# Normed x in pieces at block A of the mixers, and the mixers' steps in a new order

## What was changed

`pieces` cuts block A at every mixer into three pieces instead of two, tiles 0 to 1, 2 to 3 and 4 to 7; block B and the feed-forward blocks keep two. `normed`, `turn_x`, `x_high` and `x_low` work by piece, the semaphore counts follow from the number of pieces, and the piece of tiles 2 to 3 is turned into the bank `m.tr[0]`. All four mixers' lists of steps are in a new order on TensorE, ScalarE and VectorE, and a few steps on GpSimd. The lists below are cut to the stretches where normed x is made and used; the other parts of `mix1` and `mix2` are reordered in the same manner, without a step added or left out.

```diff
+def pieces(e, t):
+    if STAGES[e][0] != "ffn" and t == 0:
+        return (0, 2), (2, 4), (4, 8)
+    return (0, 4), (4, 8)
+def turned_at(m, e, t, n):
+    lo, hi = pieces(e, t)[n]
+    bank = m.tr[0] if lo == 2 else m.acc[t][lo // 4]
+    return bank[:, 0:(hi - lo) * P]
...
-    def turn_x(e, t, half):
+    def turn_x(e, t, n):
+        lo, hi = pieces(e, t)[n]
         if kind != "ffn":
-            pe.wait_ge(*s.xn_ready[t].at(2 * mixer_turn(e) + half + 1))
+            pe.wait_ge(*s.xn_ready[t].at(normed_count(e, t, n)))
...
-        for i in range(4):
-            k = 4 * half + i
-            p = pe.transpose(m.acc[t][half][:, i * P:(i + 1) * P], source[:, t, k * P:(k + 1) * P], ident)
+        for k in range(lo, hi):
+            p = pe.transpose(turned_at(m, e, t, n)[:, (k - lo) * P:(k - lo + 1) * P], source[:, t, k * P:(k + 1) * P], ident)
...
 # mix1, TensorE
         turn_x(e, 0, 0)
+        turn_x(e, 0, 1)
         turn_hidden(f, LAST, 1)
-        turn_x(e, 0, 1)
         zdt_part(0, 0)
         down(f, LAST, 1, 0)
         down(f, LAST, 1, 1)
+        turn_x(e, 0, 2)
+        zdt_part(0, 1)
         vu_part(0, 0)
-        zdt_part(0, 1)
         zdt_part(0, 2)
+        zdt_part(0, 3)
         vu_part(0, 1)
-        zdt_part(0, 3)
+        turn_x(e, 1, 0)
         vu_part(0, 2)
-        turn_x(e, 1, 0)
         turn_x(e, 1, 1)
...
 # mix2, TensorE
         gate_up(f, LAST, 0, 0)
+        gate_up(f, LAST, 0, 1)
+        gate_up(f, LAST, 0, 2)
         gate_up(f, LAST, 1, 0)
-        down(f, LAST - 1, 1, 0)
-        gate_up(f, LAST, 0, 1)
-        down(f, LAST - 1, 1, 1)
-        gate_up(f, LAST, 0, 2)
         gate_up(f, LAST, 0, 3)
         gate_up(f, LAST, 1, 1)
         turn_hidden(f, LAST, 0)
         gate_up(f, LAST, 1, 2)
         gate_up(f, LAST, 1, 3)
         down(f, LAST, 0, 0)
+        down(f, LAST, 0, 1)
         turn_hidden(f, LAST, 1)
-        down(f, LAST, 0, 1)
+        down(f, LAST - 1, 1, 0)
+        down(f, LAST - 1, 1, 1)
+        turn_x(e, 0, 0)
         down(f, LAST, 1, 0)
+        turn_x(e, 0, 1)
         down(f, LAST, 1, 1)
-        turn_x(e, 0, 0)
-        turn_x(e, 0, 1)
+        turn_x(e, 0, 2)
         lat_part(0, 0)
         lat_part(0, 1)
+        lat_part(0, 2)
         turn_x(e, 1, 0)
+        lat_part(0, 3)
         turn_x(e, 1, 1)
-        lat_part(0, 2)
-        lat_part(0, 3)
...
         up_queries(1, 1)
         turn_queries(0)
+        rq_part(1, 0)
+        up_keys(1)
         rq_part(1, 1)
+        turn_keys(0)
+        rq_part(0, 3)
+        rq_part(1, 2)
         rv_part(0, 0)
         rv_part(0, 1)
-        rq_part(1, 2)
-        turn_keys(0)
         rq_part(1, 3)
+        rv_part(0, 2)
+        rv_part(1, 0)
+        turn_rotary(0, 1)
+        rv_part(0, 3)
+        rv_part(1, 1)
         turn_queries(1)
...
 # VectorE, both kinds of mixer
-    def normed(e, t, half):
-        cols = slice(512 * half, 512 * half + 512)
+    def normed(e, t, n):
+        lo, hi = pieces(e, t)[n]
+        cols = slice(lo * P, hi * P)
...
 # mix2, VectorE
+        hidden(f, LAST, 0)
+        split(1)
+        hidden_low(f, LAST, 0)
         split(1)
         hidden_low(f, LAST - 1, 1)
-        split(1)
-        split(1)
-        split(1)
-        hidden(f, LAST, 0)
-        split(1)
-        hidden_low(f, LAST, 0)
         split(1)
+        update(e, 0, 0)
         hidden(f, LAST, 1)
-        split(1)
-        update(e, 0, 0)
+        gains()
+        update(e, 0, 1)
         hidden_low(f, LAST, 1)
-        update(e, 0, 1)
         x_mean(e, 0)
-        update(e, 1, 0)
         normed(e, 0, 0)
         normed(e, 0, 1)
+        normed(e, 0, 2)
+        split(1)
+        x_low(e, 0, 0)
+        update(e, 1, 0)
```

More of the change, by code:

```diff
@@ L69, in mixer_turn, with piece_count, normed_count, piece_of @@
     return sum(k != "ffn" for k, _ in STAGES[:e])
+def pieces(e, t):
+    if STAGES[e][0] != "ffn" and t == 0:
+        return (0, 2), (2, 4), (4, 8)
+    return (0, 4), (4, 8)
+def piece_count(e, t, i):
+    return sum(len(pieces(n, t)) for n in range(e)) + i + 1
+def normed_count(e, t, i):
+    return sum(len(pieces(n, t)) for n in range(e) if STAGES[n][0] != "ffn") + i + 1
+def piece_of(e, t, q):
+    return [lo for lo, _ in pieces(e, t)].index(2 * q) if 2 * q in [lo for lo, _ in pieces(e, t)] else None
+def turned_at(m, e, t, n):
+    lo, hi = pieces(e, t)[n]
+    bank = m.tr[0] if lo == 2 else m.acc[t][lo // 4]
+    return bank[:, 0:(hi - lo) * P]
 def unit_widths():
@@ L402, in release @@
         s.freed[u] = signal.at(signal.raised)
-    def turn_x(e, t, half):
+    def turn_x(e, t, n):
         kind = STAGES[e][0]
+        lo, hi = pieces(e, t)[n]
         if kind != "ffn":
-            pe.wait_ge(*s.xn_ready[t].at(2 * mixer_turn(e) + half + 1))
+            pe.wait_ge(*s.xn_ready[t].at(normed_count(e, t, n)))
         elif e:
-            pe.wait_ge(*s.x_ready[t].at(2 * (e - 1) + half + 1))
-        elif t and half == 0:
+            pe.wait_ge(*s.x_ready[t].at(2 * (e - 1) + n + 1))
+        elif t and n == 0:
             pe.wait_ge(s.x_b_loaded, 16)
         source = m.x if kind == "ffn" else m.mg
-        for i in range(4):
-            k = 4 * half + i
-            p = pe.transpose(m.acc[t][half][:, i * P:(i + 1) * P], source[:, t, k * P:(k + 1) * P], ident)
+        for k in range(lo, hi):
+            p = pe.transpose(turned_at(m, e, t, n)[:, (k - lo) * P:(k - lo + 1) * P], source[:, t, k * P:(k + 1) * P], ident)
         p.then_inc(*s.x_turned[t].up())
@@ L424, in gate_up @@
             pe.wait_ge(*s.hid_done[t].at(11 * f + j))
-        if j == 0 and q % 2 == 0:
-            pe.wait_ge(*s.x_split[t].at(2 * e + q // 2 + 1))
+        if j == 0 and piece_of(e, t, q) is not None:
+            pe.wait_ge(*s.x_split[t].at(piece_count(e, t, piece_of(e, t, q))))
         if t == 0 or j in (0, LAST):
@@ L464, in part @@
         u = u0 + q
-        if first and q % 2 == 0:
-            pe.wait_ge(*s.x_split[t].at(2 * e + q // 2 + 1))
+        if first and piece_of(e, t, q) is not None:
+            pe.wait_ge(*s.x_split[t].at(piece_count(e, t, piece_of(e, t, q))))
         pe.wait_ge(*s.low_done.at(u + 1))
@@ L785, in mix1 @@
         vu_part(1, 0)
-        vu_part(1, 1)
         zdt_part(1, 2)
         zdt_part(1, 3)
+        vu_part(1, 1)
         vu_part(1, 2)
+        vu_part(0, 3)
+        vu_part(1, 3)
+        gate(0)
         gate(1)
-        gate(0)
+        decay_sums()
         conv_tile(0)
-        vu_part(1, 3)
-        decay_sums()
         gate(2)
@@ L798, in mix1 @@
         conv_tile(4)
+        lru_gates()
         conv_tile(3)
-        lru_gates()
-        conv_tile(5)
+        spatial(1)
         conv_tile(6)
         spatial(0)
-        conv_tile(7)
-        spatial(1)
+        turn_spatial(1)
+        conv_tile(5)
         turn_spatial(0)
         conv_tile(8)
-        turn_spatial(1)
+        conv_tile(7)
+        output(1, 0)
+        chunk_scores()
         conv_tile(9)
-        chunk_scores()
-        output(1, 0)
+        output(0, 0)
         output(1, 1)
-        output(0, 0)
         turn_inputs(0)
@@ L818, in mix1 @@
         output(0, 2)
+        chunk_state()
+        output(0, 3)
+        from_state()
         chunk_outputs(1)
-        chunk_state()
         output(1, 2)
-        from_state()
-        output(0, 3)
         turn_normed(0)
@@ L1069, in mix2 @@
         rk_part(0, 2)
+        rk_part(1, 0)
+        turn_latent(1)
+        rk_part(1, 1)
         rk_part(0, 3)
         up_queries(0, 0)
-        turn_latent(1)
-        rk_part(1, 0)
         up_queries(0, 1)
         up_keys(0)
-        rk_part(1, 1)
+        rq_part(0, 0)
         rk_part(1, 2)
-        rq_part(0, 0)
         rk_part(1, 3)
         rq_part(0, 1)
-        rq_part(1, 0)
         rq_part(0, 2)
         up_queries(1, 0)
-        rq_part(0, 3)
-        up_keys(1)
         up_queries(1, 1)
         turn_queries(0)
+        rq_part(1, 0)
+        up_keys(1)
         rq_part(1, 1)
+        turn_keys(0)
+        rq_part(0, 3)
+        rq_part(1, 2)
         rv_part(0, 0)
         rv_part(0, 1)
-        rq_part(1, 2)
-        turn_keys(0)
         rq_part(1, 3)
-        turn_queries(1)
-        turn_rotary(0, 0)
[L1096 to L1102, removed]
-        scores_second(0)
[L1104 to L1109, removed]
+        rv_part(0, 2)
[3 more added lines that the diff above has]
+        rv_part(1, 1)
+        turn_queries(1)
+        rv_part(1, 2)
+        rv_part(1, 3)
+        turn_rotary(1, 0)
+        turn_rotary(1, 1)
+        turn_keys(1)
+        rg_part(0, 0)
+        turn_rotary(0, 0)
+        rg_part(0, 1)
+        scores_first()
+        rg_part(1, 0)
+        scores_second(0)
+        scores_second(1)
+        rg_part(1, 1)
         retain(0)
-        scores_second(1)
-        rg_part(1, 0)
-        rg_part(1, 1)
         turn_weights(0, 0)
@@ L1116, in mix2 @@
         rg_part(0, 3)
+        rg_part(1, 2)
+        turn_weights(1, 0)
         values(0)
         retained(0)
```

(292 more changed lines are left out.)

161 lines of the change are left out of this document (29 added, 132 removed).

## What the kernel has to compute

```python
for l in range(DEPTH):                      # first stack
    f = swiglu(rms_norm(x, ffn1_pre_g[l]), ffn1_w_gu[l], ffn1_w_down[l])
    x = x + 0.5 * rms_norm(f, ffn1_post_g[l])
    m = hybrid_mixer(rms_norm(x, mix_pre_g[l]), mix_w_in[l], mix_w_out[l], ...)
    x = x + rms_norm(m, mix_post_g[l])
    f = swiglu(rms_norm(x, ffn2_pre_g[l]), ffn2_w_gu[l], ffn2_w_down[l])
    x = x + 0.5 * rms_norm(f, ffn2_post_g[l])
# hybrid_mixer: h @ w_in (2566 columns), then a gated linear recurrence, a chunked state-space
# mixer and a spatial gating unit side by side, their outputs @ w_out
# second stack: the same frame without the post norms; its mixer is retention (4 heads of 128) and
# latent attention (8 heads of 64 + 32) side by side, from one w_in and into one w_o
```

## The kernel as it stood

| what | value |
|---|---|
| median of 3 runs | 1940.05 us (1939.92 to 1940.29) |
| the profiled execution's own time | 1940.62 us |
| its span | 1939.3 us |
| TensorE (PE) busy | 1918.2 us, 99% |
| VectorE (DVE) busy | 1195.9 us, 62% |
| ScalarE (ACT) busy | 1094.5 us, 56% |
| GpSimd (POOL) busy | 171.3 us, 9% |
| granted TensorE clock | 1.00 throughout |
| matmul 128x512, first of three into ps_gu | 401 ns mean |
| HBM read | 347.57 MB, 180 GB/s |
| chain of waits, share by engine | PE 94%, DVE 3%, ACT 1%, issue 1% |

### Its profile

How to read it: one execution, slowest core, us unless ns; L and a number is a source line. 1 busy time by engine, 2 the same in 40 slices (tenths; PEclk the granted TensorE clock), 3 DMA queues, 4 the chain that set the end, 5 groups by cost and what they waited for, 6 DMA issues and landing times.

```text
span 1939.3 us, 24430 instructions
## 1 busy us (share of the span) xinstructions
PE 1918.2 (99%) x9304; PEld 1601.8 (83%) x9304; DVE 1195.9 (62%) x1861; ACT 1094.5 (56%) x1883; POOL 171.3 (9%) x217
## 2 busy tenths in 40 slices
PE   7999999999999999999999999999999999999999
PEld 6888898888888898888888888888888888888887
DVE  6555787555655678655655567665566556766554
ACT  6555776555554586655555556654555555665543
POOL 6000140000000013000000006000000000600000
PEclk9999999999999999999999999999999999999999
DMA  7565536555566453655565544455556554445553
GB/s 250 195 218 178 180 120 217 200 179 181 170 228 207 152 196 123 204 198 187 171 205 192 191 153 141 146 185 184 192 174 208 185 196 154 152 134 184 193 195 109
DMA packets 96772, 350.22 MB, mean 181 GB/s; under 512 B 10896, under 2 KB 11024, under 8 KB 96400
## 3 DMA queue, kind: packets, MB, share of 16 engines
q1 hardware_dynamic: 94176, 339.57, 52.3%
q10 hardware_dynamic: 2448, 9.09, 1.5%
q0 software_dynamic: 32, 0.00, 0.0%
HBM read 347.57 MB, written 1.05 MB: 180 GB/s over the span
## 4 chain that ended last, share of the span: by engine, by line
PE 94%; DVE 3%; ACT 1%; issue 1%; DMA 0%; POOL 0%; SPq 0%; ACTq 0%; POOLq 0%; DVEq 0%
PE ps_gu L396 18%; PE ps_gu L398 18%; PE ps_gu L397 18%; PE ps_acc L396 9%; PE ps_acc L398 9%; PE ps_acc L397 9%; PE ps_tr L443 2%; PE ps_gu L629 1%; PE ps_gu L630 1%; PE ps_gu L631 1%; PE ps_acc L416 1%; DVE sb_wl L1864 1%; DMA sb_raw<-stream 0%; PE ps_gu L990 0%; PE ps_tr L396 0%
## 5 line engine op out<-in xcount | busy, mean ns | idle before, releaser
L396 PE MATMUL ps_gu<-sb_wh,sb_xh 128*128 128x512 f32 (+2 forms) x1600 | 641.9, 401 | 2.9 <-DVE sb_xl L1911 1.5
L398 PE MATMUL ps_gu<-sb_wh,sb_xl 128*128 128x512 f32 (+2 forms) x1600 | 624.0, 390 | 0.0
L397 PE MATMUL ps_gu<-sb_wl,sb_xh 128*128 128x512 f32 (+2 forms) x1600 | 621.5, 388 | 0.0
L1859 DVE SCALAR_TENSOR_TENSOR sb_wl<-sb_raw,sb_gpre,sb_wh 128x512 fp32r<-128x512 f32 x352 | 263.6, 749 | 245.7 <-ACT sb_wh L1190 245.7
L1864 DVE TENSOR_TENSOR sb_wl<-sb_raw,sb_wh 128x1024 fp32r<-128x1024 f32 (+2 forms) x296 | 357.8, 1224 | 48.3 <-ACT sb_wh L1193 47.2
L398 PEld LDWEIGHTS ps_gu<-sb_wh,sb_xl 128*128 128x128 f32 x1600 | 300.5, 188 | 63.1
L1193 ACT ACTIVATE sb_wh<-sb_raw 128x1024 fp32r<-128x1024 f32 (+2 forms) x296 | 305.2, 1043 | 82.4 <-DMA sb_raw<-stream 63.7
L396 PEld LDWEIGHTS ps_gu<-sb_wh,sb_xh 128*128 128x128 f32 x1600 | 300.9, 188 | 60.1 <-DVE sb_xl L1911 3.2
L397 PEld LDWEIGHTS ps_gu<-sb_wl,sb_xh 128*128 128x128 f32 x1600 | 301.8, 189 | 54.9
L1189 ACT ACTIVATE sb_wh<-sb_raw,sb_gpre 128x512 fp32r<-128x512 f32 x352 | 251.7, 715 | 143.1 <-PE ps_acc L398 131.6
L396 PE MATMUL ps_acc<-sb_wh,sb_fr 128*128 128x512 f32 (+1 forms) x768 | 300.1, 391 | 1.3 <-DVE sb_fr L1922 1.2
(11 more groups left out here) (255 smaller groups left out, 1520.9 us busy)
## 6 DMA issues: line engine op xcount, KB each, us to landing
sb_raw<-stream SPq DMA_DIRECT2D x628, 512.0 KB, 4.4
sb_raw<-stream SPq DMA_DIRECT2D x8, 416.0 KB, 3.8
sb_raw<-stream SPq DMA_DIRECT2D x8, 390.0 KB, 3.6
sb_gpost<-post_gains ACTq DMA_DIRECT2D x6, 512.0 KB, 6.1
sb_params<-params ACTq DMA_DIRECT2D x2, 1128.5 KB, 8.0
sb_scratch<-gain_rows ACTq DMA_DIRECT2D x4, 512.0 KB, 7.1
sb_raw<-stream SPq DMA_DIRECT2D x4, 384.0 KB, 3.2
sb_x<-x SPq DMA_DIRECT2D x2, 512.0 KB, 6.7
```

The source lines that it names most:

```text
L396: pe.matmul(out, xh, wh, start=start, stop=False)
L397: pe.matmul(out, xh, wl, start=False, stop=False)
L398: return pe.matmul(out, xl, wh, start=False, stop=stop)
L1859: stt(m.wl[:, u % RING, 0:512], m.raw[:, u % RAW, 0:512], m.gpre[:, e, k:k + 1], m.wh[:, u % RING, 0:512].bitcast(F32), ALU.mult, ALU.subt ...
```

## Forecast, written ahead of the run

TensorE, busy 99% of 1939.3 us, was taken as the bound, with only mixer bubbles to win (ceiling 7.3 us). Gains of 2.5, 1.6 and 1.5 sum to 5.6 us, less 1.1 of new waits: 1935.6 us, range 1932.8 to 1938.8.

## Timing with the edit

Run time stayed within half a per cent, down by 0.14%.

| kernel | median | lowest to highest | runs |
|---|---|---|---|
| before | 1940.08 us | 1939.69 to 1940.59 | 22 |
| changed | 1937.38 us | 1936.37 to 1938.52 | 22 |

The ratio is 0.9986, 95% interval 0.998 to 0.9991: the change saves 2.7 us, 0.14%. The changed kernel also scatters over 2.2 us where the old one stays within 0.9. The profiled execution took 1938.2 us and its span is 1936.8 us, so it is one of the longer ones. The trace of before spans 1939.3 us.

What follows compares the result with a forecast made beforehand.

Steps and rivals of the forecast that it cites:

- The likeliest class, faster by over 0.2%: Whole kernel: a time below 1936.2 us, given a chance of 0.52, against 0.4 for within 0.2% and 0.08 for slower.
- what was set against the gain: At the mixers: 1.1 us of new short waits, from added small operations and half two's normed x coming due sooner.
- mixer 1, waits: Mixer 1: shorter steps ahead of the first turn and the hidden turn win about 1.5 us for both mixers.
- mixer 2, old waits gone: Mixer 2: filler removes the first part's wait and a small one, about 2.5 us; the queries' turn and two restarts, 1.6.
- The start's waits on the constants and x: Kernel start, outside the mixers: TensorE's waits there were said to stay, as the change can win only at the mixers.
- ahead of the turn of x between two feed-forward blocks: Stages between two feed-forward blocks: their waits were said to stay, as the change can win only at the mixers.
- one more small operation at each step: ScalarE and VectorE at the mixers: one added small operation per step, a reason for the 1.1 us of new waits.
- block B's normed x, said to come due too soon: Half two at the mixers: normed x due only 3.9 us after its last down product, against a chain of about 3.5.
- used this to make its gain larger: TensorE in the mixers: each restart hides about 0.16 us; about 14 restarts add 2.2 us to the ceiling.
- A shorter first piece: Mixer 1: a quarter of normed x shortens the step ahead of the first turn by about 0.3 us, the hidden turn 0.6.
- The way to the other side: All four mixers: reordered splits of ScalarE and VectorE come late for TensorE, 1.5 us a mixer, giving 1941; slower had 0.08.

## Review

### Why the prediction was right in its direction and forecast too large a gain

The forecast was 1935.6 us, a gain of 4.5 us, within 1932.8 to 1938.8. Measured were 1937.38 us, a gain of 2.7. The sign and the range held. The likeliest class, faster by over 0.2%, did not: the gain is 0.14%. That the range held is in part luck: what was set against the gain came out 3.3 us too small, and the waits taken away gave 1.2 us more than forecast. The kernel before was split at the same instructions as the changed one, and every distance from one matmul's start to the next compared (2.46 us won in these two traces):

| term, us, all four mixers | forecast | in the traces |
|---|---|---|
| mixer 1, waits | 1.5 | 1.7 |
| mixer 2, old waits gone | 4.1 | 5.1 |
| new waits | -1.1 | -2.5 |
| loss between matmuls where no wait is listed | 0 | -1.9 |
| sum | 4.5 | 2.4 |

- **What bounds the kernel.** TensorE is busy 99% before and after (1918.2 and 1918.5 us), with as many matmuls, and the gain is idle time taken away. The start's waits on the constants and x (5.4 and 4.0 us after) and the 0.61 us, twice, ahead of the turn of x between two feed-forward blocks stayed, as forecast.
- **The main cause of the shortfall, and the step that missed, is what was set against the gain.** 1.1 us was set for new short waits and nothing for anything else; it came to 4.4 us, 2.5 in new waits and 1.9 in losses that no wait is listed for. All new waits of note are in mixer 2: from start to start and beyond a matmul's slot (its distance to the next where nothing is waited for), TensorE lost 0.70 and 0.85 us for ScalarE's copy of the key part and twice 0.46 us for the low half of block A's third piece. Of the two reasons given for the 1.1 us, one more small operation at each step did cost, at that low half; block B's normed x, said to come due too soon, met no listed wait. The copy's wait is in neither.
- **Losses without a listed wait.** They grew by 0.5 us in both mixers 1 and by 1.4 in both mixers 2. They are spread over many places: at the first turns of mixer 1, now two and two, 0.18 us is lost between the pieces. Idle time is counted from the drawn end of a matmul, 0.16 us behind its slot of 0.23, so a start late by less than that shows no wait. The prediction used this to make its gain larger and not to look for losses of the same kind. In mixer 2 they grew by 0.7 us a mixer in the changed kernel, by 0.6 with the new order and no cut, and by 0.4 with the cut and the old order; what makes each of them stays open.
- **Mixer 1, forecast 1.5 us for both.** The same instructions start 0.57 us earlier behind the first and a further 0.69 us behind the second: 1.26 us. A shorter first piece was to bring the first turn forward by 0.3 us and the hidden turn by 0.6. The first piece's step is that much shorter (0.48 us against 0.75), but the first turn came only 0.05 us sooner, because VectorE makes one more weight split ahead of block A's update and starts normed x 0.22 us later (198.40 against 198.18 us); the loss ahead of the hidden turn fell from 0.57 to 0.30 us. The rest is the first part, which waits no longer (0.30 us each time). With the cut alone the kernel took 1939.77 us, with the new order alone 1939.25 (in the first mixer 1 TensorE idled 0.37 us ahead of the first turn and 0.92 ahead of the first part), and with the pieces' steps placed in mixer 1 as in the change but the other steps left as they were 1940.20, against 1940.2 before. By its trace the last one lost it to a third weight split of VectorE ahead of the third piece's low half (3.23 us of splits against 2.35).
- **Mixer 2, old waits, forecast 4.1 us.** They went: 1.3 us at the queries' turn and the first part's 0.75 us are no longer in the trace. From start to start they and the small ones beside them were 5.1 us, more than forecast.
- **Where the two new waits come from.** The low half's belongs to the cut, which gives VectorE two more small operations ahead of it, with weight splits between. With the new order and no cut in mixer 2 it was gone, and the two mixers 2 won 1.05 and 0.68 us where they had won 0.67 and 0.53; the time, 1937.02 against 1937.38 us, points the same way but within the scatter. The copy's wait belongs to the order, as it stayed in that kernel (1.1 us in both mixers 2). The copy stands in ScalarE's list behind three weight splits. Ahead of them ScalarE idled 2.58 us for the weight stream, whose transfer was issued only when VectorE had finished a split.
- **They were not taken back one by one.** With the copy put ahead of the three splits its wait went, and the kernel took 1940.01 us, 2.6 worse: TensorE waited 3.0 us for the query heads. VectorE had fallen back 1.9 us, 0.5 of it for the copy itself, which delayed ScalarE's splits, and 1.4 because three of its splits took longer while GpSimd's rotation, started 3.1 us earlier, ran beside them. With the low half ahead of one split it took 1938.34 us, 1.0 worse: TensorE waited 1.8 us for the weights of that split.
- **The way to the other side,** reordered splits that come late and eat all of the gain, was the right kind of loss: set at 1.5 us in each of four mixers, its waits came in mixer 2 alone, about 1.2 us each time.

What stays open: the scatter of the changed kernel, 2.2 us against 0.9. It idles more for the stream (75.7 us of ScalarE's idle time against 63.7), but the other kernels do not bear that out: with the copy early ScalarE idled 71.7 us for it and the runs lay within 0.8 us, with the order alone 67.2 us and 1.9.

### What to carry to other kernels

A wait taken from the bounding engine is worth its size only if the helper engines have slack where its work moves to; count their operations between the old and the new position, weight splits included, before the gain is summed. On an engine that is busy 99%, compare starts of the same instruction and not listed idle times: here 1.9 us of new loss was in no list of waits. In mixer 1 the finer cut paid only with lists that let the small piece pass, and in mixer 2 it seems to cost where VectorE is already behind, so cut and order are to be tried by stage, not for all stages at once. Moving one step earlier can wake a third engine: here a 0.6 us copy made early cost 2.6 us, by the trace for the most part through GpSimd.

### What the runs showed of the hardware

VectorE's subtraction of two SBUF inputs, 128x1024, takes 1.22 us when GpSimd is idle. While GpSimd's two-input operations ran, the pair of them took 3.91 us instead of 2.35, and GpSimd's own 128x256 product 1.74 us instead of 0.74. The Trainium skill, "GPSIMD Engine Reference", section "Key points", says that GpSimd shares its SBUF interfaces with VectorE and contends with VectorE instructions that have two SBUF inputs. The trace agrees: about 0.8 us more for each of the two.

An instruction of TensorE that had waited costs more than the idle time listed: the matmul at 1172.77 us is listed with 0.54 us idle, and started 0.70 us later than its slot of 0.23 us would have had it.
